# Router on rows ahead of their norm, the norm on ScalarE and GpSimd, and the first expert's rows picked by products with a 0/1 matrix

### Which function is being tuned?

```python
def layer_norm(x, g, b):
    mu = x.mean(-1, keepdims=True)
    var = jnp.square(x - mu).mean(-1, keepdims=True)
    return (x - mu) * lax.rsqrt(var + LN_EPS) * g + b
...
    h = gated_mixer(x, ...)                              # ends in merged @ w_o
    x = layer_norm(ALPHA * x + h, ln_mix_g[l], ln_mix_b[l])
    m = grouped_moe(x.reshape(B * S, D), router_w, ...)
    x = layer_norm(ALPHA * x + m.reshape(B, S, D), ln_ffn_g[l], ln_ffn_b[l])
...
def grouped_moe(x2d, router_w, w_gu, w_dn):              # 16 experts in 4 groups
    probs = jax.nn.softmax(x2d @ router_w, axis=-1)
    # best group by the sum of its two largest; the two largest experts in it
    gate_w = top_vals / top_vals.sum(-1, keepdims=True)
    # tokens sorted by expert into blocks of rows; per block:
    a, b = jnp.split(xb @ w_gu[e], 2, axis=-1)
    y = (jax.nn.silu(a) * b) @ w_dn[e]
```

### What was edited?

The router now multiplies the rows as they stand after the residual, ahead of the norm. Its weights are scaled by the norm's gain and centred over the 1024 inputs once, during the mixer; the row's inverse deviation is applied to the logits and the bias's part is added. Transposes and router products of three tiles move in among the output projection. The normed rows are formed beside this, by ScalarE (scale and shift) and GpSimd (gain, bias). The softmax's division is left out, since neither the choice nor the gate weights depend on it; the running counts over tiles move into accumulating products. Expert 0's rows are no longer gathered: products of the normed rows with a 0/1 matrix give them already transposed, in four pairs of row slices, split pair by pair, and one lookup and gather remains, for expert 1. The order of VectorE's and ScalarE's cuts and tables around block 0 is rewritten, the block table moves to block 1, and the first chunks use other buffers, in order 0, 1, 2 and so on.

```diff
-        RAW_KB = (32, 40, 48, 160, 176.5, 144, 152, 0, 8, 16, 24, 184.5)
-        raw_e = raw_m + [at(f"raw_e{s}", [P, CH], F32, RAW_KB[s]) for s in range(RM, RE)]
-        hi_e = hi_m + [at("hi_e2", [P, CH], F32R, 136)]
-        lo_e = lo_m + [at("lo_e2", [P, CH], F32R, 168.5)]
+        RAW_KB = (160, 176.5, 40, 48, 144, 152, 32, 0, 8, 16, 24, 184.5)
+        SHARED = {2: 1, 3: 2, 6: 0}
+        raw_e = [raw_m[SHARED[s]] if s in SHARED else at(f"raw_e{s}", [P, CH], F32, RAW_KB[s]) for s in range(RE)]
+        hi_e = [at("hi_e2", [P, CH], F32R, 136)] + hi_m
+        lo_e = [at("lo_e2", [P, CH], F32R, 168.5)] + lo_m
...
-        pe_sel = at("pe_sel", [P, NT, P], F32, 128)
+        pe_sel = at("pe_sel", [P, 2, NT, P], F32, 128)
...
-                    fetch(3, wgu_v[0, 3])
+                    fetch(0, wgu_v[0, 0])
...
-                    fetch(4, wgu_v[0, 4])
+                    fetch(1, wgu_v[0, 1])
...
-            for c in (1, 2, 5, 6, 0, 7):
-                if c < RM:
-                    last = max(n for n in range(NM) if n % RM == c)
+                sp.dma_start(dst, src).then_inc(raw_in_m[n % RM], 16)
+            for c in range(2, GU):
+                if c in SHARED:
+                    last = max(n for n in range(NM) if n % RM == SHARED[c])
                     sp.wait_ge(lo_ready, last + 1)
-                elif c == 5:
+                elif c == 4:
                     sp.wait_ge(m_ready, KT)
                 elif c == 7:
                     sp.wait_ge(wo_done, NT)
@@ -414,8 +425,7 @@
...
-                    sp.wait_ge(x1_last, 1)
+                    sp.wait_ge(x1_ready, NT)
...
-                if t < NT - 1:
-                    pool.wait_ge(ln1_scaled, t + 1)
-                    pool.tensor_tensor(x1[:, t], x1[:, t], lnm[:, 1], ALU.add).then_inc(x1_ready, 1)
-                    pool.wait_ge(x1_ready, t + 1)
-                else:
-                    pool.wait_ge(x1_last, 1)
+                pool.wait_ge(ln1_scaled, t + 1)
+                pool.tensor_tensor(x1[:, t], x1[:, t], lnm[:, 0], ALU.mult).then_inc(ln1_gain, 1)
+                pool.wait_ge(ln1_gain, t + 1)
+                pool.tensor_tensor(x1[:, t], x1[:, t], lnm[:, 1], ALU.add).then_inc(x1_ready, 1)
...
-            def transpose_x1(t):
-                if t < NT - 1:
-                    pe.wait_ge(x1_ready, t + 1)
-                else:
-                    pe.wait_ge(x1_last, 1)
+            def transpose_z(t):
+                pe.wait_ge(lnv, 4 * t + 1)
                 for k in range(KT):
                     mm = pe.transpose(ps[:, 2 * t + k // 4, k % 4 * P:(k % 4 + 1) * P],
                                       x1[:, t, k * P:(k + 1) * P], ident)
                 mm.then_inc(x1_T, 1)
...
-                if (c, t) == order[-1]:
-                    transpose_x1(0)
+                if (c, t) == (3, 2):
+                    transpose_z(0)
+                elif (c, t) == (2, 3):
+                    transpose_z(1)
+                    router_logits(0)
+                elif (c, t) == (3, 3):
+                    transpose_z(2)
...
-            pe.wait_ge(small_in, 80)
-            def router_logits(t):
-                pe.wait_ge(x1T_sb, t + 1)
...
-            transpose_x1(1)
-            router_logits(0)
             router_logits(1)
-            transpose_x1(2)
-            transpose_x1(3)
+            transpose_z(3)
             router_logits(2)
             router_logits(3)
...
-            pe.wait_ge(ones_set, 1)
             selv = sel.rearrange("p t e -> p (t e)")
-            pe.matmul(ps[:, 1, 0:NT * NE], upper, selv, start=True, stop=True)
-            pe.matmul(ps[:, 3, 0:NT * NE], ones, selv, start=True, stop=True).then_inc(rank_mm, 1)
-            def lookup(i):
-                pe.wait_ge(sel_blk, i + 1)
+            pe.matmul(ps[:, 1, 0:NT * NE], upper, selv, start=True, stop=False, skip_group_check=True)
+            for t in range(NT - 1):
+                rest = NT - 1 - t
+                mm = pe.matmul(ps[:, 1, (t + 1) * NE:NT * NE].rearrange("p (t e) -> p t e", e=NE), ones,
+                               sel[:, t].unsqueeze(1).to_broadcast([P, rest, NE]), start=False, stop=(rest == 1),
+                               skip_group_check=True)
+            mm.then_inc(rank_mm, 1)
+            for t in range(NT):
+                mm = pe.matmul(ps[:, 3, 0:NE], ones, sel[:, t], start=(t == 0), stop=(t == NT - 1))
+            mm.then_inc(rank_mm, 1)
+            def pick_rows(pair):
+                if pair == 0:
+                    pe.wait_ge(x1_ready, NT)
+                    pe.wait_ge(sel_blk, 1)
+                for k in (2 * pair, 2 * pair + 1):
+                    for t in range(NT):
+                        mm = pe.matmul(ps[:, 6 + pair % 2, k % 2 * P:(k % 2 + 1) * P], x1[:, t, k * P:(k + 1) * P],
+                                       pe_sel[:, 0, t], start=(t == 0), stop=(t == NT - 1))
+                mm.then_inc(row_T, 1)
+            def lookup():
+                pe.wait_ge(sel_blk, 2)
                 for t in range(NT):
-                    mm = pe.matmul(ps[:, 4, 0:2], pe_sel[:, t], vt[:, i, t, 0:2], start=(t == 0), stop=(t == NT - 1))
+                    mm = pe.matmul(ps[:, 4, 0:2], pe_sel[:, 1, t], vt[:, t], start=(t == 0), stop=(t == NT - 1))
                 mm.then_inc(idx_mm, 1)
...
-                pe.wait_ge(xel_ready, i + 1)
-                pe.wait_ge(xeh_ready, i + 1)
                 if q0:
+                    pe.wait_ge(xel_ready, i)
+                    pe.wait_ge(xeh_ready, i)
                     pe.wait_ge(he_ready, i)
                 for c in range(GU):
                     q = q0 + c
+                    if q0 == 0:
+                        if c in (2, 4):
+                            pick_rows(c // 2 + 1)
+                        if c % 2 == 0:
+                            pe.wait_ge(row_hi, c // 2 + 1)
+                            pe.wait_ge(row_lo, c // 2 + 1)
...
-                    if c == 0 and isinstance(i, int) and i == 0:
-                        lookup(1)
+                    if q == 1:
+                        lookup()
...
-            lookup(0)
-            transpose_rows(0)
+            pick_rows(0)
+            pick_rows(1)
             gate_up(0, 0, 0)
...
+            def z_T(t):
+                act.wait_ge(x1_T, t + 1)
+                if t >= 2:
+                    act.wait_ge(logits, t - 1)
+                act.activation(x1T[t % 2], ps[:, 2 * t:2 * t + 2].rearrange("p a c -> p (a c)"), ACT.Copy
+                               ).then_inc(x1T_sb, 1)
+            def standardise(t):
+                act.wait_ge(nmr_ready, t + 1)
+                act.activation(x1[:, t], x1[:, t], ACT.Identity, scale=rstd[:, t], bias=nmr[:, t]).then_inc(ln1_scaled, 1)
+            cut_e(0, 0)
+            for t in range(NT):
+                if t < NT - 1:
                     deviation(t, lnv, 4 * t + 4, lsd)
-                if t < NT - 1:
-                    act.wait_ge(lrstd, 3 * t + 3)
-                    act.wait_ge(gv, t + 1)
-                    act.activation(x1[:, t], x1[:, t], ACT.Copy, scale=rstd[:, t]).then_inc(ln1_scaled, 1)
-                if t >= 1:
-                    act.wait_ge(x1_T, t)
-                    if t >= 3:
-                        act.wait_ge(logits, t - 2)
-                    act.activation(x1T[(t - 1) % 2], ps[:, 2 * t - 2:2 * t].rearrange("p a c -> p (a c)"), ACT.Copy
-                                   ).then_inc(x1T_sb, 1)
-                if t == 3:
-                    cut_e(0, 0)
-            act.wait_ge(rv, 2)
+                    if t == NT - 2:
+                        act.wait_ge(wo_used, 3)
+                        cut_e(0, 1)
+                    z_T(t)
+                else:
+                    z_T(t)
+                    deviation(t, lnv, 4 * t + 4, lsd)
+                    act.activation(warm, cst[:, 36:37], ACT.Exp)
+                standardise(t)
+            act.wait_ge(rv, NT + 2)
             act.activation(pr, pr, ACT.Exp).then_inc(r_exp, 1)
-            for m in range(1, HE):
-                cut_e(0, m)
+            act.wait_ge(wo_done, NT)
+            cut_e(0, 2)
...
-            rows_hi(0)
-            body(0, 0, 0, GU, skip=HE, prev=False, prev2=False)
+            def picked_hi(pair):
+                act.wait_ge(row_T, pair + 1)
+                act.activation(xeh[:, 2 * pair:2 * pair + 2], pair_bank(pair), ACT.Copy).then_inc(row_hi, 1)
+            def pair_bank(pair):
+                return ps[:, 6 + pair % 2, 0:2 * P].rearrange("p (k c) -> p k c", c=P)
+            picked_hi(0)
+            picked_hi(1)
+            cut_e(0, 3)
+            cut_e(0, 4)
+            picked_hi(2)
+            cut_e(0, 5)
+            cut_e(0, 6)
+            picked_hi(3)
+            cut_e(0, 7)
+            act.wait_ge(chunk_used, GU)
+            act.activation(he, two_banks(0), ACT.Silu).then_inc(silu_done, 1)
+            rows_hi(1)
...
+                if s == 22:
+                    dve.wait_ge(small_in, 80)
```

(160 more changed lines are left out.)

28 lines of the change are left out of this document (11 added, 17 removed).

### What did one profiled run look like?

The page is one execution under the profiler, slowest core; times in us unless marked ns, Lnnn a source line. Parts: engine busy times, 40 slices in busy tenths (PEclk is TensorE's granted clock), DMA queues, the critical chain, the costliest instruction groups (busy, mean ns, idle before and its releaser), DMA issues.

```text
span 1047.9 us, 11757 instructions
## 1 busy us (share of the span) xinstructions
PE 928.5 (89%) x4302; PEld 745.0 (71%) x4302; DVE 831.3 (79%) x753; ACT 625.4 (60%) x553; POOL 195.6 (19%) x95
## 2 busy tenths in 40 slices
PE   6999999999999992879999999999999999988620
PEld 5788797777868782668787778777788887655410
DVE  3498768665747487688899889998998988999858
ACT  3323535442642332457878887788877778988622
POOL 1300000000000031240213111302040002258415
PEclk9999999999989985889999999999999999999865
DMA  9742122122323745369999999999999999999141
GB/s 291 216 135 91 63 67 74 61 81 81 121 76 126 267 178 214 124 239 398 403 392 394 409 411 397 394 413 397 405 397 389 375 387 384 402 411 392 45 166 80
DMA packets 70562, 271.08 MB, mean 259 GB/s; under 512 B 6840, under 2 KB 26300, under 8 KB 52593
## 3 DMA queue, kind: packets, MB, share of 16 engines
q1 hardware_dynamic: 63344, 252.72, 63.0%
q0 software_dynamic: 7168, 17.68, 5.0%
HBM read 265.07 MB, written 13.69 MB: 266 GB/s over the span
## 4 chain that ended last, share of the span: by engine, by line
PE 64%; DVE 21%; issue 6%; ACT 6%; DMA 2%; DVEq 0%; ACTq 0%; POOL 0%; POOLq 0%
PE ps L907 21%; PE ps L942 12%; PE ps L587 8%; PE ps L588 8%; PE ps L592 8%; DVE lo_m L1434 7%; DVE lo_e L1434 3%; PE ps L877 2%; ACT hi_m L1126 2%; DVE ot L1404 1%; ACT hi_e L1126 1%; DVE stats L1416 1%; ACT sc L1043 1%; PE ps L615 1%; PE ps L642 1%
## 5 line engine op out<-in xcount | busy, mean ns | idle before, releaser
L1434 DVE TENSOR_TENSOR lo_m<-raw_e,hi_m 128x2048 fp32r<-128x2048 f32 x102 | 231.8, 2286 | 33.1 <-ACT hi_m L1126 32.6
L1126 ACT ACTIVATE hi_m<-raw_e 128x2048 fp32r<-128x2048 f32 x102 | 194.5, 1915 | 52.6 <-PE ps L907 38.7
L1434 DVE TENSOR_TENSOR lo_e<-raw_e,hi_e 128x2048 fp32r<-128x2048 f32 x51 | 116.4, 2283 | 11.0 <-ACT hi_e L1126 9.7
L587 PE MATMUL ps<-xh,hi_m 128*128 128x512 f32 x288 | 116.3, 404 | 2.3 <-ACT hi_m L1003 2.3
L588 PE MATMUL ps<-xl,hi_m 128*128 128x512 f32 x288 | 113.7, 395 | 0.0
L1126 ACT ACTIVATE hi_e<-raw_e 128x2048 fp32r<-128x2048 f32 x51 | 97.7, 1915 | 21.9 <-PE ps L942 11.2
L1229 DVE TENSOR_TENSOR lo_m<-raw_m,hi_m 128x2048 fp32r<-128x2048 f32 x27 | 61.8, 2291 | 59.6 <-ACT hi_m L986 59.6
L907 PE MATMUL ps<-lo_m,xeh 128*128 128x512 f32 x344 | 97.3, 405 | 6.5 <-DVE lo_m L1434 4.1
L907 PE MATMUL ps<-hi_m,xeh 128*128 128x512 f32 x344 | 93.7, 395 | 2.4 <-DVE xel L1599 2.4
L907 PEld LDWEIGHTS ps<-lo_m,xeh 128*128 128x128 f32 x344 | 63.4, 191 | 30.6 <-DVE lo_m L1434 18.8
L1262 DVE SCALAR_TENSOR_TENSOR cacc<-hg,cwt,cacc 128x512 f32<-128x512 f32 x120 | 82.2, 745 | 0.0
(11 more groups left out here) (296 smaller groups left out, 1737.3 us busy)
## 6 DMA issues: line engine op xcount, KB each, us to landing
raw_e<-in_expert_w_gate_up SPq DMA_DIRECT2D x85, 1024.0 KB, 7.5
raw_e<-in_expert_w_down SPq DMA_DIRECT2D x68, 1024.0 KB, 8.7
raw_m<-in_expert_w_gate_up SPq DMA_DIRECT2D x51, 1024.0 KB, 7.7
raw_m<-in_w_in SPq DMA_DIRECT2D x20, 1024.0 KB, 5.5
raw_m<-in_w_o SPq DMA_DIRECT2D x4, 1024.0 KB, 4.9
yt<-yd SPq DMA_DIRECT2D x4, 1024.0 KB, 7.9
gtab<-grow POOLq DMA_DIRECT2D x3, 768.0 KB, 9.0
xt<-in_x SPq DMA_DIRECT2D x4, 512.0 KB, 5.6
```

Of the source, the lines that this page charges most:

```text
L587: pe.matmul(dst, a1, b1, start=first, stop=False)
L1126: act.activation(hi_e[q % HE], raw_e[q % RE], ACT.Copy).then_inc(hi_ready, 1)
L1434: dve.tensor_tensor(lo_e[q % HE], raw_e[q % RE], hi_e[q % HE].bitcast(F32), ALU.subtract).then_inc(lo_ready, 1)
```

### How fast was the old version?

| | |
|---|---|
| median of 3 runs | 1053.17 us |
| the profiled execution | 1049.79 us, its span 1047.9 us |
| busy share of the span | TensorE 89%, VectorE 79%, ScalarE 60%, GpSimd 19% |
| chain that ended last, by engine | PE 64%, DVE 21%, ScalarE 6%, issue 6%, DMA 2% |
| hardware queue | 252.72 MB, its packets 63.0% of 16 engines' span |
| 380 to 400 us | TensorE busy 16.03 us at a granted clock of 0.71; DMA share 0.86 |
| 420 to 430 us | TensorE busy 7.56 us at a granted clock of 0.54; DMA share 0.12 |
| 440 to 450 us | TensorE busy 6.23 us, VectorE 9.69 us; DMA share 0.57 |

### What was predicted before the run?

One serial chain from the last tile's residual to the split of gathered rows bounds the kernel; first expert product 19 us earlier, block 0 7 more, table 2 back: 24, from 1053 to 1029 us; predicted 1028, range 1017 to 1038.

### Faster or slower?

Faster: a run takes 0.74% less time than it did.

The changed kernel takes 1044.38 us (median of 6 runs, 1042.6 to 1048.91) against 1053.17 us, a ratio of 0.9926 with a 95% interval of 0.9903 to 0.995. The forecast was 1028 us, with a range from 1017 to 1038: of 24 us, some 8 came. The profiled execution took 1045.13 us, its span is 1043.1 us.

The account below looks back on a forecast made before the run.

Parts of the forecast that it names:

- Norm and router: Before expert choice: last norm (5.7 us), first chunk's cut (1.9) and softmax's division (0.7) leave the chain; router work adds about 2.
- the last norm: On the last tile, from the end of its residual to the end of its scaling: 5.7 us taken off the chain.
- Router work inside the output projection: Ahead of the last residual: router work moved into the output projection adds about 2 us to the chain.
- Lookup and gather for picks: Before the first expert product: lookup, index arithmetic and issue (3.7 us), gather (7.2), transposes (2.0) go; picking products add 2.5.
- The first two pairs: Ahead of the first expert product: products that pick the rows add about 2.5 us for these pairs.
- The running counts: In the expert choice: taking them off the chain saves 1.9 us.
- Block 0: First expert product to multiplied hidden rows: 25 us instead of 32, with the table moved and cuts free sooner; 7 us won.
- Block table: Moved out of block 0, it now loads block 1, which costs perhaps 2 us.
- The gain is kept to the end: After block 0: the whole weight stream starts earlier, using idle transfer time before block 1, so the gain moves whole.
- the way to no gain that the prediction named: Refills wait for VectorE's late cuts, the saturated stretch ends where it did, 1053 us; chance of within 0.3%: 0.04.

### Why the prediction had the direction right and the size wrong

The main cause of the measured outcome: of the forecast gain of 24 us some 16 did not come, and 8.6 of these are missing in the router and norm part, 6.8 of them because GpSimd's two passes per tile hold VectorE's small steps up. With the two passes alone left out the kernel takes 1037.67 us instead of 1044.38; with two passes put in that write a tile nothing reads it takes 1043.13 us. The gain that did come rests on the first expert's rows, which are picked by products with a 0/1 matrix instead of looked up and gathered. With the gather alone put back the kernel takes 1050.17 us, a ratio of 1.0 (0.9983 to 1.0017) to the kernel before. The rest of the change then cancels out: by the profiles 2.3 us are lost up to the expert choice and 3.7 in block 1, and 6.4 are won in block 0 (26.0 us for 32.4).

The forecast's sum, 24 us, by stretches, each measured in the profiles before and after. A residual is VectorE's first step on a tile behind the output projection; a cut is the step that splits a weight chunk into its high and low part; blocks 0 and 1 are the first two expert blocks; the hidden product is VectorE's last step on block 0's hidden rows, and the first down product TensorE's first one with an expert's down weights. The second row is the norm (5.7), the cut (1.9) and the softmax's division (0.7), the third the counts (1.9), lookup (3.7), gather (7.2) and transposes (2.0) less 2.5 for the picks:

| stretch | forecast, us | measured, us |
|---|---|---|
| first to last residual | +2 | 15.83 to 22.04: +6.2 |
| last residual to the end of the expert choice | -8.3 | 21.49 to 17.57: -3.9 |
| choice to the first expert product | -12.3 | 19.54 to 9.59: -10.0 |
| first product to block 0's hidden product | -7 | 32.40 to 29.44: -3.0 |
| hidden product to the first down product | +2 | 27.54 to 30.40: +2.9 |
| first down product to the end | 0 | 563.70 to 563.94: +0.2 |

- **Norm and router, -6.3 forecast, +2.3 measured; here the prediction failed.** It took the last norm, 5.7 us, off the chain as if moving the passes to ScalarE and GpSimd were free for VectorE. GpSimd now runs eight passes of about 2.35 us in this stretch instead of three, and VectorE's small instructions with two tensor operands last until the pass beside them ends: 2.04, 2.25, 2.22 and 1.63 us instead of 0.16 to 0.23. Leaving the passes out ends the choice 6.8 us earlier, so this alone is most of the 8.6 us that are missing here. By the two profiles 3.5 of the 6.8 us lie ahead of the last residual and 1.4 on the step of 1.63 us. The other 1.9 lie between the last residual and the last tile's logits (9.91 us against 8.03), where TensorE, after a wait of 3.08 us for that residual, runs the last transposes at a granted clock of 0.50; without the passes they run at 1.00. The profile before had shown the hold already: VectorE's centring of a tile, with two tensor operands, took 1.28 us alone and 1.97 beside a GpSimd pass (386.05 us). The Trainium skill has the rule in "SBUF — State Buffer", section "SBUF: two separate sides": a pair of ports is shared by VectorE and GpSimd, taken for a whole instruction by whoever comes first, and on VectorE's side by instructions in a two-port mode or, against a GpSimd instruction that reads SBUF, with two SBUF inputs. The trace agrees: 2.22 us for an instruction that takes 0.16 alone. The rule would have changed the sum: a pass that overlaps a small step puts up to its 2.35 us on the chain.
- **Router work inside the output projection, +2 us: right.** With the passes gone and VectorE's cut of the second weight chunk moved behind it, the last residual still waits for TensorE, 18.02 us after the first, 2.2 us more than before.
- **Lookup and gather for picks, -12.3 forecast, -10.0 measured: mechanism right, two terms mis-sized.** The rows are picked in four pairs of slices. The first two pairs were put at 2.5 us and took 5.9, for 16 products in 32 records. TensorE had waited through the expert choice, and its granted clock was 0.61 there (the profile before shows 0.50 from 400 to 420 us); at clock 1.00 in block 0 the other two pairs take 1.9 and 1.8 us, so each pair would cost 1.9 even at full clock. The running counts gave 0.6 us instead of 1.9, since the products that now hold them reach VectorE 0.7 us later behind the choice (2.26 us against 1.55). In turn the split of the gathered rows, 2.4 us that the sum had not counted, went from the chain as well.
- **Block 0, -7 forecast, -3.0 measured; a term is missing.** The prediction counted VectorE's delays but put the other two pairs of picks at nothing, 3.7 us on a TensorE that is busy 27.03 of 28.40 us there. With the picks replaced by the gather, this stretch takes 26.0 us, 6.4 less than before: the 7 us were nearly right for the new order alone.
- **Block table, +2 forecast, +2.9 measured: right in kind.** It stands on the chain in block 1 for 4.8 us. With the table alone moved to the end of block 0, into VectorE's wait of 4.73 us for ScalarE, the stretch falls by 2.8 us and the kernel takes 1040.95 us.
- **The gain is kept to the end: right.** In the eight kernels profiled the time from the first down product to the end is 563.6 to 564.1 us, whatever went before; the way to no gain that the prediction named, refills that keep the stream from starting earlier, did not happen.

The hold in the kernel before, VectorE's centring without a GpSimd pass beside it and with one:

```profile
370.22 1.28 DVE L1404 SCALAR_TENSOR_TENSOR x<-x,mv,lnm 128x1024 f32<-128x1024 f32 x1
...
384.58 2.35 POOL L492 TENSOR_TENSOR x<-x,lnm 128x1024 f32<-128x1024 f32 x1 [2.27 <-ACT x L1135]
...
386.05 1.97 DVE L1404 SCALAR_TENSOR_TENSOR x<-x,mv,lnm 128x1024 f32<-128x1024 f32 x1
```

The windows of the changed kernel that show TensorE's clock (length, busy time of PE, PEld, DVE, ACT, POOL, then granted clock, DMA share, GB/s):

```profile
370.00:392.00 22.00, 20.02 (x117) 17.05 (x115) 19.23 (x31) 9.15 (x10) 11.29 (x7) 0.98 0.17 63
395.40:402.00 6.60, 6.60 (x32) 6.53 (x31) 1.45 (x9) 3.82 (x5) 4.63 (x4) 0.50 1.00 412
...
413.60:419.50 5.90, 5.90 (x34) 5.90 (x34) 2.89 (x3) 0.38 (x1) 1.34 (x2) 0.61 0.61 217
419.60:448.00 28.40, 27.03 (x141) 22.59 (x140) 22.81 (x49) 12.21 (x10) 10.73 (x7) 1.00 0.54 197
```

The router products of the last two tiles (395.4 to 402 us, clock 0.50) run at the lower level, 1.2 GHz, after the wait for the last residual. The first picks, after the wait for the expert choice, have a mean of 0.61, so most of their time is at that level too. Block 0 runs at 1.00, 2.4 GHz.

What stays open is which part of the 6.8 us belongs to which of the two passes, as only both together were taken out, and what makes up the other 1.8 of the 8.6 us. VectorE's cut of the second chunk, which now stands ahead of the last residual, changed nothing when it alone was moved behind it (1045.15 us), since it then meets GpSimd's passes elsewhere.

### What carries over to other kernels?

A pass moved from VectorE to GpSimd leaves VectorE free only where VectorE has nothing with two tensor operands in SBUF to do meanwhile; beside a chain of tiny steps it can cost more than it saved, here 6.8 us on the chain for eight passes, against 5.7 us that were to be saved. When work replaces a transfer on TensorE behind a wait, price it at the clock that the waiting stretch shows, and count what of it falls into a stretch where TensorE is already full. With a saturated stream behind, a microsecond won before it was a microsecond at the end in all eight profiles, so a small table of 4.8 us was worth placing in a wait: 2.8 us.

### What did the runs show of the hardware that was not expected?

The hold goes both ways: a GpSimd pass that starts while VectorE's cut of 2.29 us runs takes 3.05 us instead of 2.35 (391.40 us in the changed kernel), and 3.04 us (396.18) with VectorE's cut of the second chunk moved behind the last tile's norm. It is not only instructions with two operands: with that cut moved, a plain copy of 128x8 numbers took 2.31 us beside a pass, where it takes 0.17 us with none beside it (397.58 us in the changed kernel). The same section of the Trainium skill, "SBUF: two separate sides" in "SBUF — State Buffer", counts instructions in a two-port mode among those that are held, which would fit this copy; no run here shows the mode. Reciprocals and sums with constants on 128x1 kept their 0.15 to 0.16 us inside a pass (386.69 us in the changed kernel, in the pass from 385.00). A step with one of its two tensors in PSUM was not held either: 0.23 us at 402.07, inside the pass from 401.80.
